# A transformer block's input projection: three reduced-precision products on 128 columns, or plain fp32 on two 64-column tiles

**Trace summary.** The page is one execution under the profiler, slowest core; times in us unless marked ns, Lnnn a source line. Parts: engine busy times, 40 slices in busy tenths (PEclk is TensorE's granted clock), DMA queues, the critical chain, the costliest instruction groups (busy, mean ns, idle before and its releaser), DMA issues.

```text
span 1508.9 us, 25571 instructions; the slowest of 8 cores (1483.8 to 1508.9 us)
## 1 busy us (share of the span) xinstructions
PE 1266.1 (84%) x11003; PEld 882.8 (59%) x11003; DVE 608.5 (40%) x1044; ACT 313.7 (21%) x565; POOL 362.4 (24%) x436
## 2 busy tenths in 40 slices
PE   3578899999988999999997777798986997666765
PEld 0235698999857988888886656575652332221211
DVE  0224667554466445877688623343424000000002
ACT  0113510001361133343324231232220000000000
POOL 1100053232004300969668657000000000000000
PEclk9679999788888999999998986897997999999999
DMA  9998799655482214322624688877899999999996
GB/s 303 321 299 285 237 290 279 209 169 180 156 268 71 57 42 138 134 71 101 208 95 135 204 239 296 262 242 248 275 335 350 339 341 340 344 342 340 342 339 251
DMA packets 103791, 357.50 MB, mean 237 GB/s; under 512 B 42668, under 2 KB 46264, under 8 KB 75520
## 3 DMA queue, kind: packets, MB, share of 16 engines
q1 hardware_dynamic: 87528, 296.95, 60.0%
q10 hardware_dynamic: 16152, 58.94, 12.0%
HBM read 333.79 MB, written 22.05 MB: 236 GB/s over the span
## 4 chain that ended last, share of the span: by engine, by line
PE 53%; DMA 29%; DVE 6%; POOL 4%; issue 3%; SPq 2%; ACT 1%; ACTq 0%; DVEq 0%; POOLq 0%
DMA buf<-w_down 11%; PE bank L893 10%; PE bank L894 9%; PE bank L895 9%; PE bank L1265 7%; DMA buf<-w_up 7%; DMA buf<-ada 6%; PE bank L1103 3%; POOL buf L865 2%; POOL buf L864 2%; PE bank L1068 2%; PE bank L980 2%; DMA buf<-adarows 1%; PE bank L1071 1%; SPq L717 1%
## 5 line engine op out<-in xcount | busy, mean ns | idle before, releaser
L1265 PE MATMUL bank<-buf 128*64 128x512 f32 x1152 | 275.5, 608 | 83.0 <-DMA buf<-w_down 41.0
L893 PE MATMUL bank<-buf 128*128 128x330 f32 (+1 forms) x832 | 300.0, 361 | 2.9 <-DVE buf L1803 1.6
L894 PE MATMUL bank<-buf 128*128 128x330 f32 (+1 forms) x832 | 293.4, 353 | 0.0
L895 PE MATMUL bank<-buf 128*128 128x330 f32 (+1 forms) x832 | 293.0, 352 | 0.0
L1265 PEld LDWEIGHTS bank<-buf 128*64 128x64 f32 x1152 | 76.8, 138 | 257.1 <-issue 110.1
L893 PEld LDWEIGHTS bank<-buf 128*128 128x128 f32 x832 | 165.3, 199 | 23.8 <-issue 11.8
L895 PEld LDWEIGHTS bank<-buf 128*128 128x128 f32 x832 | 165.2, 199 | 8.3
L894 PEld LDWEIGHTS bank<-buf 128*128 128x128 f32 x832 | 165.9, 199 | 6.9
L842 POOL CAST buf<-buf 128x1024 fp32r<-128x1024 f32 x30 | 34.2, 1139 | 395.8 <-DMA buf<-wst 395.8
L865 POOL TENSOR_TENSOR buf<-buf 68x30 f32<-68x30 f32 (+9 forms) x180 | 122.6, 681 | 14.1
L864 POOL TENSOR_TENSOR buf<-buf 68x30 f32<-68x30 f32 (+9 forms) x180 | 111.2, 618 | 14.1
(11 more groups left out here) (241 smaller groups left out, 1429.4 us busy)
## 6 DMA issues: line engine op xcount, KB each, us to landing
buf<-w_up SPq DMA_DIRECT2D x64, 1024.0 KB, 32.4
buf<-w_down SPq DMA_DIRECT2D x64, 1024.0 KB, 32.6
buf<-ada SPq DMA_DIRECT2D x32, 1024.0 KB, 10.4
buf<-adaquarters SPq DMA_DIRECT2D x32, 1024.0 KB, 19.8
buf<-adarows ACTq DMA_DIRECT2D x60, 512.0 KB, 6.6
buf<-wst SPq DMA_DIRECT2D x52, 512.0 KB, 5.0
buf<-w_out SPq DMA_DIRECT2D x16, 1024.0 KB, 16.5
buf<-wvu SPq DMA_DIRECT2D x16, 512.0 KB, 5.7
```

What stands on the lines that cost most here:

```text
L893: pe.matmul(dst, wh[slot][:, c], high, start=k == 0, stop=False)
L894: pe.matmul(dst, wh[slot][:, c], rest, start=False, stop=False)
L895: mm = pe.matmul(dst, wl[slot][:, c], high, start=False, stop=k == KT - 1)
L1265: mm = pe.matmul(dst[hs, :], lhs, piece[:, columns(b, h)], start=first, stop=last_one)
```

**Timings so far.**

- time, median of 3 runs: 1501.66 us (1493.41 to 1503.43)
- the profiled execution's own time, and its span: 1512.58 us, 1508.9 us
- spans of the 8 cores: 1483.8 to 1508.9 us, granted clock 0.913 to 0.943
- HBM read, written: 333.79 MB, 22.05 MB

**Reference program.**

```python
def modulation(...):            # shift, scale, gate rows from silu(c) @ ada_w
    ...
zl = jnp.matmul(xl * (1.0 + sc1) + sh1, w_in[l])      # 512 latent tokens x 2048 @ 2048 x IN_COLS
zc = jnp.matmul(xc * (1.0 + csc1) + csh1, w_in[l])    # 256 context tokens
ya_l = chunk_gmlp(zl[..., :A_WIDTH], zl[..., A_WIDTH:b0], gm_ws[l], gm_bs[l])
yb_l, yb_c = rwkv_mixer(zl[..., b0:c0], zc[..., b0:c0], ...)   # w_raw = w0 + tanh(wd) @ w2, a = sigmoid(a0 + ad @ a2): the rates
yc_l, yc_c = na_mixer(zl[..., c0:], zc[..., c0:], na_rpb[l], ctx_out)
mix_l = jnp.matmul(jnp.concatenate([ya_l, yb_l, yc_l], axis=-1), w_out[l])
xl = layer_norm(ALPHA * xl + g1 * mix_l, ln1_g[l], ln1_b[l])
xl = layer_norm(ALPHA * xl + g2 * sq_relu_mlp(xl * (1.0 + sc2) + sh2, w_up[l], w_down[l]), ln2_g[l], ln2_b[l])
```

**Patch.** Tokens and weights are used as fp32, unsplit. A tile's 128 columns become two matmuls of 64 columns that write partitions 0 to 63 and 64 to 127 of the same bank; the wide columns are paired by column half, by token half, or by 64 and 2 tokens; the rates' three matmuls (weights, and two parts of the bias) become two pairs. The splits on GpSimd, ScalarE and VectorE go, and so do their semaphores and buffers; the ring has twelve raw half tiles of 1024 columns instead of four (six or seven in some stretches). ScalarE writes the modulated tokens to their final buffer.

```diff
-RING0, RINGR, RING1, RINGX = 3, 4, 4, 2
+RING0, RINGR, RING1 = 3, 4, 12
...
-    order += [("q", g, x) for g in range(2) for x in range(8)]
+    order += [("q", g, x) for x in range(8) for g in range(2)]
...
 def slot1(n):
-    if PLACE["q", 0, 0] <= n <= PLACE["q", 1, 7]:
-        return n % (RING1 + RINGX + 1)
-    return (n - FIRST_WIDE + RING1) % (RING1 + RINGX) if FIRST_WIDE <= n < FIRST_LORA else n % RING1
+    return n % RING1
...
-            for done, n in enumerate(n for n in range(POOLED) if not by_scalar(n)):
-                ...
-                G.tensor_copy(wh[slot], raw[slot]).then_inc(high_p, 1)
-                G.tensor_tensor(wl[slot], raw[slot], wh[slot].bitcast(F32), ALU.subtract).then_inc(split_p, 1)
...
             def tile_step(n, k):
...
-                    pe.matmul(dst, wh[slot][:, c], high, start=k == 0, stop=False)
-                    pe.matmul(dst, wh[slot][:, c], rest, start=False, stop=False)
-                    mm = pe.matmul(dst, wl[slot][:, c], high, start=False, stop=k == KT - 1)
+                    for hs in heads:
+                        mm = pe.matmul(dst[hs, :], raw[slot][:, c][:, hs], tokens, start=k == 0, stop=k == KT - 1)
...
             def columns(kind, g, key):
...
-                        pe.matmul(dst, hi, wh[slot][:, c], start=k == 0, stop=False)
-                        pe.matmul(dst, lo, wh[slot][:, c], start=False, stop=False)
-                        mm = pe.matmul(dst, hi, wl[slot][:, c], start=False, stop=k == KT - 1)
+                        if kind == "v":
+                            parts = [(dst[hs, :], xm[:, k, ZW + T * h:ZW + T * h + T], piece) for h, hs in enumerate(heads)]
+                        elif kind == "u":
+                            parts = [(dst[hs, 0:w // 2], xm[:, k, ZW:ZW + T], piece[:, w // 2 * h:w // 2 * h + w // 2]) for h, hs in enumerate(heads)]
+                        else:
+                            parts = [(dst[a:b, 0:w], xm[:, k, OWN * W + a:OWN * W + b], piece) for a, b in ((0, T), (T, W))]
+                        for to, tokens, weights in parts:
+                            mm = pe.matmul(to, tokens, weights, start=k == 0, stop=k == KT - 1)
...
             def rates(name, j, src, at):
...
-                    pe.matmul(dst, lws[:, P * at:P * at + P], group(src, g), start=True, stop=False)
-                    sides = ind_r[0:2, a:b, None].to_broadcast([2, b - a, T])
-                    for part in range(2):
-                        mm = pe.matmul(dst, lwb_parts[0:2, P * (2 * part + at):P * (2 * part + at) + P], sides, start=False, stop=part == 1)
+                    sides = ind[0:2, a:b, None].to_broadcast([2, b - a, T])
+                    for h, hs in enumerate(heads):
+                        pe.matmul(dst[hs, :], lws[:, P * at + HD * h:P * at + HD * h + HD], group(src, g), start=True, stop=False)
+                    for h, hs in enumerate(heads):
+                        mm = pe.matmul(dst[hs, :], lwb[0:2, P * at + HD * h:P * at + HD * h + HD], sides, start=False, stop=True)
...
         def half_row(eng, i):
...
             if i >= RINGR:
                 eng.wait_ge(used_dve, i - RINGR + 1)
-            else:
-                eng.wait_ge(used1, PLACE["q", 1, 7] + 1)
```

More of the change, by code:

```diff
@@ L50 @@
 XW = ZW + P
+ROOM = 8 * 1024 + 32 * ZW
 TOK = NCK * T
@@ L168, in product_ends @@
     ends = {("z", n, 1): (1, PLACE["t", n, 1]) for n in range(NTILES)}
-    for kind, g, key in (("q", 0, ("q", 0)), ("q", 1, ("q", 1)), ("v", 0, ("v",)), ("u", 0, ("u",)), ("rg", 0, ("rg", 0)), ("rg", 1, ("rg", 1))):
+    for kind, g, key in (("q", 1, ("q",)), ("v", 0, ("v",)), ("u", 0, ("u",)), ("rg", 0, ("rg", 0)), ("rg", 1, ("rg", 1))):
         ends[key] = (1, PLACE[kind, g, 7])
@@ L197, in bank_uses @@
     tile(1)
-    add(("q", 0), 4, "s")
-    add(("q", 1), 5, "s")
+    add(("q",), 4, "s")
     add(("qT",), 6, "s")
@@ L354, in build_block @@
         f1 = lambda n, dt=F32: take(n, dt, first)
[L356 to L361, removed]
+        raw = [f1(PIECE) for _ in range(RING1)]
+        xm = f1(KT * XW).rearrange("p (k t) -> p k t", k=KT)
+        f1(ROOM - RING1 * PIECE - KT * XW)
         late_first = ExitStack()
[L363 to L366, removed]
+        take(2 * KT * P, F32, late_first)
         rows_s = take(RING0 * D, F32, late_first)
@@ L369, in build_block @@
         racc = rows_s[:, 0:D]
[L370 to L373, removed]
         rring = [rows_s[:, D + PIECE * b:D + PIECE * b + PIECE] for b in range(RINGR)]
@@ L410, in build_block @@
         HR, KS = f0(2 * T), f0(T)
-        lwb_parts, ind_r = f0(4 * P, F32R), f0(NI, F32R)
+        f0(4 * P + NI)
         lws, lwb = f0(3 * P), f0(2 * P)
@@ L476, in build_block @@
         rows_copied, rows_turned = sem("modulation_rows_copied"), sem("modulation_rows_on_partitions")
-        rawld = [sem(f"raw_slot_{b}_loaded") for b in range(RING1 + RINGX + 1)]
-        high_a, high_p = sem("high_parts_by_scalar"), sem("high_parts_by_pool")
-        split_p, split_v, used1 = sem("pieces_split_by_pool"), sem("pieces_split_by_vector"), sem("pieces_used")
+        rawld = [sem(f"raw_slot_{b}_loaded") for b in range(RING1)]
+        used1 = sem("pieces_used")
         setup, silu = sem("small_inputs_loaded"), sem("silu_steps")
         xld = [sem(f"tokens_slot_{b}_loaded") for b in range(2)]
-        xmod, xhigh, xsplit = (sem("tokens_" + n) for n in ("modulated", "high_part", "split"))
-        xmasked = sem("tokens_beyond_ends_cleared")
+        xmod, xmasked = sem("tokens_modulated"), sem("tokens_beyond_ends_cleared")
         mod_ev, v_mod = sem("modulation_copied"), sem("modulation_scales_ready")
@@ L489, in build_block @@
         A = {n: sem("gmlp_" + n) for n in ("load", "var", "std", "ln", "steps", "done", "receptance")}
-        F = {n: sem("features_" + n) for n in ("load", "bias", "weights", "convolved", "lora", "sums", "squares", "roots", "bonus",
+        F = {n: sem("features_" + n) for n in ("load", "weights", "convolved", "lora", "sums", "squares", "roots", "bonus",
                                                "late", "inner", "receptances", "scaled", "stored", "low_stored",
@@ L525, in full @@
             return filled[USES[key][0]]
[L527 to L532, removed]
         def wait_slot(eng, n):
@@ L538, in wait_slot, with wait_loaded @@
                 eng.wait_ge(used1, prior + 1)
[L539 to L545, removed]
-            else:
-                eng.wait_ge(split_p, n - mine + 1)
+        def wait_loaded(eng, n):
+            eng.wait_ge(rawld[slot1(n)], 16 * turn1(n) + 16)
         def wait_piece2(eng, n):
@@ L559, in inst, with query @@
             return slice(T * i, T * i + T)
+        def query(j):
+            return inst(2 * (j % 3) + j // 3)
         def of_pair(x):
@@ L890, in tile_step @@
                     key = ("z", n, part)
-                    high, rest = (within_chunks(m[:, k, :], a, b) if n < LORA else m[:, k, W * a:W * b] for m in (xh, xl))
+                    tokens = within_chunks(xm[:, k, :], a, b) if n < LORA else xm[:, k, W * a:W * b]
                     dst = (fill(key) if k == 0 else banks[USES[key][0]])[:, 0:(T if n < LORA else W) * (b - a)]
-                    pe.matmul(dst, wh[slot][:, c], high, start=k == 0, stop=False)
-                    pe.matmul(dst, wh[slot][:, c], rest, start=False, stop=False)
-                    mm = pe.matmul(dst, wl[slot][:, c], high, start=False, stop=k == KT - 1)
+                    for hs in heads:
+                        mm = pe.matmul(dst[hs, :], raw[slot][:, c][:, hs], tokens, start=k == 0, stop=k == KT - 1)
                     if k == KT - 1 and key[2] == 0:
@@ L904, in tiles @@
                         if k % 8 == 0:
-                            wait_split(pe, PLACE["t", n, k // 8])
+                            wait_loaded(pe, PLACE["t", n, k // 8])
                         tile_step(n, k)
@@ L908, in tiles, with queries @@
                             yield
+            def queries():
+                for x in range(8):
+                    for g in range(2):
+                        n = PLACE["q", g, x]
+                        wait_loaded(pe, n)
+                    if x == 0:
+                        dst = fill(("q",))[:, 0:QW]
+                    for k in (2 * x, 2 * x + 1):
+                        for g, hs in enumerate(heads):
+                            mm = pe.matmul(dst[hs, :], xm[:, k, ZW:ZW + T], raw[slot1(PLACE["q", g, x])][:, QW * (k % 2):QW * (k % 2) + QW],
+                                           start=k == 0, stop=k == KT - 1)
+                    mm.then_inc(used1, 2)
+                    yield
@@ L910, in columns @@
             def columns(kind, g, key):
                 w = WIDTH[kind]
-                rows = dict(q=T, v=P, u=T, rg=W)[kind]
                 for x in range(8):
                     n = PLACE[kind, g, x]
-                    slot = slot1(n)
-                    wait_split(pe, n)
+                    wait_loaded(pe, n)
```

(106 more changed lines are left out.)

16 lines of the change are left out of this document (removed).

**Predicted.** TensorE's input projection was taken as the bound from first loads to first solves; 10, 55, 15 and 35 us make 115 us, with 20 to 25 behind about 137, from 1502 us to 1365 us, range 1315 to 1425 us.

**Outcome.** Slower: a run takes 8.1% more time than it did.

| | before | after |
|---|---|---|
| median of 4 runs each | 1502.55 us | 1628.13 us (1611.89 to 1638.05) |
| ratio, 95% interval | | 1.081 (1.072 to 1.091): slower |
| the profiled execution's own time, and its span | 1512.58, 1508.9 us | 1624.58, 1622.8 us |
| read and written in memory | 333.79, 22.05 MB | 333.79, 22.05 MB |

The ratios with an interval leave out executions in which the cores of one die ran at a lower granted clock and over 1% longer; the medians and ranges take in all.

A forecast was written before the change was run, and what follows sets the result against it.

The forecast's parts named there:

- the price of a pair: Projection tiles on TensorE: 0.433 us per 512-column fp32 pair, 0.67 us for 792 columns, saving 0.42 us a step, 175 us overall.
- The other side that I named: Projection tiles: plain fp32 costs four passes, a step takes 1.31 us, the kernel about 1580 us; chance of slower 0.03.
- The wide columns: Wide columns, between the attention pairs and the next five tiles: bounded by their loads, gaining 15 us.
- The rest of the sum: Gains up to the first solve, 115 us, plus some 20 to 25 us behind it: about 137 us.
- the queries and the six attention pairs: Stages ahead of the wide columns: about 10 us gained at the queries and 55 us in six attention pairs.
- the loads of the modulation rows: Attention pairs of 43.0 us: 16 modulation rows of 1.60 us on VectorE plus softmax stop the gain at about 32 us.
- The next five tiles: Projection tiles after the wide columns, up to the first solve: 35 us gained.
- The first solve: First block solve on GpSimd: 115 us earlier, the sum of all gains ahead of it.
- the solves and the end: Behind the first solve: TensorE gets back only slack between last solve and its scan, some 20 to 25 us.
- GpSimd's solves: Feature pairs: TensorE's 50.4 us a pair may fall to 40, but solves 57 us apart limit the gain.
- the removed splits: Splits dropped from GpSimd, ScalarE and VectorE: all three engines are freed; no separate size given.

**Why the prediction was wrong.**

The prediction said 1365 us; the change made the kernel slower, 1502.55 to 1628.13 us, ratio 1.081 (1.072 to 1.091).

**The main cause.** A plain fp32 matmul took the time of four passes over its moving columns, with 64 columns of weights as with 128, where the three reduced-precision matmuls are three passes. A step of a projection tile moves 462 and 330 columns (448 and 320 in the attention tiles): it took 1.09 us in three products and takes 1.357 in plain fp32, two 64-column tiles side by side. The Trainium skill says in "FP8 and Floating Point Precision", section "TensorE Precision Notes", that true fp32 takes four passes through the array. The runs here agree: 792 columns times four at 2.4 a nanosecond are 1.32 us, against 1.357 measured. Put alone into the kernel before, with every split kept, the plain fp32 tiles made it 1578.08 us against 1499.68, ratio 1.052 (1.045 to 1.059): 78 of the 126 us. Another 29 to 31 us are a pair of unequal widths in the wide columns (below), and the last 17 or so are within what the granted clock and the spread of the runs make.

**The step that failed: the price of a pair.** I had priced a pair of 64-column fp32 matmuls of 512 columns at 0.433 us from a row of the last stage, "17.32 us, x80": 80 matmuls, 40 pairs. But the trace writes two records for each plain fp32 matmul. The 80 were 40 matmuls, 20 pairs, and a pair took 0.866 us. That gave a step of 0.67 us in place of 1.34 and turned a loss of 0.27 us a step into a gain of 0.42. The profile could have told: the matmuls on the loads of the modulation vectors are 4 for each of 32 loads, 128 in the program, and their row said x256; that of the reduced-precision products said x832 for 832 in the program. I had taken the records for instructions, without counting one line against its loops. The other side that I named, four passes, 1.31 us a step and about 1580 us, was right in its mechanism and within 4% of the step; I gave a slower kernel 3 in 100, because the same miscounted row seemed to speak against it. That its 1.31 us came so near was luck: it was scaled from 846 ns, the mean duration of single records that ran from 592 to 1063 ns in that trace, and not a distance between matmuls.

**That the two halves run side by side was right, and gains nothing.** With one half of each tile left out for 15 of its 16 steps, six steps took 8.13 us as against 8.14 with both. With one 128-column matmul in place of the pair they took 8.19, and the kernel's time did not fall (1602.4 us in its quickest execution, 1629 to 1631 in three more, against 1611.89 to 1638.05). Halving a 128-column matmul and pairing the halves came back to the same rate.

**The wide columns were mis-sized.** I had expected loads to bound them and 15 us to be gained. The receptances and gates are paired as 64 tokens and 2 tokens. Such a pair took 1.73 us, against 0.87 for a pair of 64 and 64 with more columns: it runs one after the other. As one matmul of 66 tokens it took 0.757 us, the stretch 24.21 instead of 55.31 us, and the kernel 1599.38 instead of 1628.13 us (ratio to before 1.061, 1.052 to 1.070): about 29 of the 126 us. From its first to its last wide column TensorE needed 56.9 us before, 78.3 after, and 47.2 with that one matmul, so the loss is this pair's; without it the wide columns gain some 10 us. The Trainium skill has a rule that bears on it ("TensorEngine Tiling (Array Packing)", section "Key Properties"): a change of the tiling mode drains the engine. The trace agrees with a serial pair, 1.73 us being more than twice the 0.75 us of 448 columns times four; that the mode changes between 64 and 2 columns is my reading and was not shown by itself.

**Granted clock.** The full sum over the 416 steps, 103 us, did not arrive when the tiles alone were changed. The first two tiles lie beside the first loads, and the first attention pair was held by its modulation rows. The clock hid a part too: the slowest core of before had a granted clock of 0.81 between 268 and 396 us, where its attention pairs took 43.0 us, 4 more than the 38.9 of cores at 0.99 and 1.00, and with plain fp32 tiles alone it ran there at 1.00. In the profiled execution of the kernel after, four cores ran at 0.81 to 0.83 from 178 to 348 us and four at 0.91 or more; the first began the wide columns at 435 to 438 us, the others at 411 to 420, and their spans were 1609.4 to 1622.8 and 1590.7 to 1604.1 us. So some 20 us of a run depend on the clock. A lower clock also costs the plain fp32 more: an attention pair took 57.8 us instead of 45.9 at 0.81 to 0.83, a step 1.587 us instead of 1.304, where the three products went from 1.08 to 1.18 us a step and the pair from 38.9 to 43.0. By my estimate, three passes over 768 columns are 0.96 us at 2.4 columns a nanosecond and 1.18 at 0.81 of that: at full clock those steps hold about 0.12 us besides the passes, and at the lower clock none that shows.

**The rest of the sum fell short too, nearly all of it ahead of the first solve.** With half of the steps left out, TensorE had the 0.69 us a step of my estimate, and the kernel took 1434.06 us, ratio 0.953 (0.947 to 0.959): a gain of 66 us, not 137. In its profiled execution, 86 us quicker than that of before, the queries and the six attention pairs gained 43.9 us, not 65: the loads of the modulation rows stood on the path for 10 to 17.6 us each, a bound that I had seen in size but not in how much it would take. The wide columns lost 21.4 us instead of gaining 15, for the unequal pairs. The next five tiles gained 34.3 us, as the 35 of the sum. The first solve came 67.5 us earlier, not 115. Behind it the solves and the end gained 16 us, where I had 20 to 25. That GpSimd's solves, 57 us apart before, would hold the feature pairs once TensorE was faster was right: they were 55.3 us apart and stood on the path.

**What the removed splits brought: nothing that shows in the time.** The kernel after with one matmul for its unequal pairs (1.061, 1.052 to 1.070) is no faster than the kernel before with plain fp32 tiles and all splits kept (1.052, 1.045 to 1.059). VectorE lost 161 us of work, GpSimd 148 and ScalarE 64. On the path, up to the first feature pair, splits on ScalarE and VectorE stood for 14 us in the latter, in 15 pieces of about 1 us. The profiled executions fit this: the former began its first feature pair 14.8 us earlier (560.13 against 574.95), its sixth 7.5 us earlier (856.56 against 864.09) and ended 1.6 us earlier (1574.3 against 1575.9). Behind the first, its feature pairs took 59.0 us or more against 58.1, and from 860 to 940 us its granted clock was 0.75 against 0.91; how much of the loss each of the two makes was not tried. That the rates are matmuls in pairs is not the reason: without the pairs the kernel took 1597.03 us.

**What to carry to other kernels.**

Before a duration is divided by a count, hold the count of one line against the loops of the program: here plain fp32 matmuls stand twice in the trace and reduced-precision ones once, and the factor of two turned the sign of the forecast. Three single-pass products on high and low parts beat one plain fp32 product here, where the splits stood on the path for some 14 us and the fourth pass cost 78; splitting a full-width matmul into two narrow ones side by side gave no rate back. Do not count on a pair of unequal widths to overlap: 64 and 2 did not, and one matmul of 66 took less than half the time. Compare profiled executions with profiled ones when you place a gain, and medians with medians.

**What the runs showed of the hardware that I had not expected.**

- A plain fp32 matmul of 128x64 or 128x128 weights takes the same 1.36 us for 792 moving columns, and two of 64 columns overlap fully: 8.14 us for six steps with both halves, 8.13 with one, 8.19 as one of 128.
- A pair of 64 and 2 stationary columns does not overlap: 1.73 us for 448 moving columns, 0.757 as one of 66.
- At a granted clock of 0.81 a step of three reduced-precision products over 768 columns takes 1.18 us against 1.08 at 1.00, one of plain fp32 1.587 against 1.304.
- Under the same program the granted clock differs from core to core for 100 us and more at a time: 0.83 on four cores and 0.91 to 0.96 on the others at 178 to 235 us of the kernel after.
- GpSimd's six solves were busy for 201.4 us in two lines after the change (101.9 and 99.5) and 233.8 before (122.6 and 111.2), with VectorE less busy in the whole span; what slows them was not tried.
